# Four tensor-engine slots of the modulation product become sixteen transposed pieces on VectorE, and GpSimd's queue spreads the condition row

### What does this kernel compute?

```python
mod = jnp.einsum('bd,de->be', jax.nn.silu(c), w_mod[l]) + b_mod[l]        # w_mod: 1024 x 6144
mod_c = jnp.einsum('d,de->e', jax.nn.silu(c_ctx), w_mod[l]) + b_mod[l]
sh_a, sc_a, g_a, sh_f, sc_f, g_f = [m[:, None, :] for m in jnp.split(mod, 6, axis=-1)]
csh_a, csc_a, ... = jnp.split(mod_c, 6, axis=-1)

h = modulate(rmsnorm(x, norm_attn[l]), sh_a, sc_a)
hc = modulate(rmsnorm(xc, norm_attn[l]), csh_a, csc_a)
mix, mix_c = token_mixers(h, hc, ...)
x = x + g_a * mix
h2 = modulate(rmsnorm(x, norm_ffn[l]), sh_f, sc_f)
x = x + g_f * ec_moe(h2, w_router[l], w_gate[l], w_up[l], w_down[l])
return rmsnorm(x, norm_final)
```

### Which lines change?

M4 to M7 leave the stream and TensorE. Their columns 2048 to 4095 become sixteen more transposed pieces, so that `vector_mod` runs 32 times instead of 16, with the bytes read unchanged. Eleven pieces (0 to 10) lie in four rooms of 4 KB a partition that are free early (in `mo`, `lat`, `zz`) and are computed in the attention rounds, the others in the four rooms of before, some at new places up to `hT11`. The first eight pieces are the gate g_a, with columns permuted so that one small transfer turns them into a row; the transposes `modT1` of TensorE are gone, and shift and scale of the second norm now come out of `vector_mod` directly. `zb0`, `gA00` and `yaT0` on ScalarE wait until the early rooms have been read. The condition row is written out and spread by GpSimd's queue, behind its memset of the first rounds, where SyncE's queue did it at W5 and M1. Since four slots are gone, two of the later slots (C0, C1) are put into other buffers, and W9 to W11 take the ring buffers in another order.

```diff
 
-STREAM = (["W0", "W1", "W2", "W3", "W4", "M0", "WC", "W5", "M1", "W6", "M2", "W7", "M3", "W8", "M4", "W9", "M5",
-           "WA", "M6", "W10", "M7", "W11", "WB", "C0", "WO0", "C1", "WO1", "X2", "KU0",
+STREAM = (["W0", "W1", "W2", "W3", "W4", "M0", "WC", "W5", "M1", "W6", "M2", "W7", "M3", "W8", "W9",
+           "WA", "W10", "W11", "WB", "C0", "WO0", "C1", "WO1", "X2", "KU0",
            "X1", "X0", "QU", "KU1", "OUT0", "OUT1"]
           + [f"{m}{g}.{i}" for g in range(NG) for m in ("G", "U", "D") for i in range(4)])
 N_DENSE = STREAM.index("G0.0")
-LATE = {"C0": 0, "WO0": 4, "C1": 1, "WO1": 0, "KU0": 1, "X2": 4, "X1": 1, "X0": 0, "QU": 1, "KU1": 0, "OUT0": 2, "OUT1": 3}
+LATE = {"C0": 4, "WO0": 1, "C1": 4, "WO1": 0, "KU0": 1, "X2": 4, "X1": 1, "X0": 0, "QU": 1, "KU1": 0, "OUT0": 2, "OUT1": 3}
 EXPERT_CYCLE = [0, 1, 4, 5, 6, 7, 2, 3, 8]
...
 
-MOD_AFTER = {"qb1": 0, "cT": 1, "za0": 2, "za1": 3, "cO1": 4, "gA11": 5, "wa10": 6, "wa11": 7}
-
-
-KEPT_AFTER = {"za1": 0, "wa11": 1}
-
-
-N_VEC = 16
-VEC_AFTER = {"wa10": [0], "ybT1": [1], "cxT11": [2, 3, 4, 5], "wb00": [6, 7], "mT00": [8, 9], "wo00": [10, 11, 12, 13], "cc0": [14, 15]}
-
-
-VEC_LOADS = {"W9": [0, 1], "M7": [2, 3], "W11": [4, 5], "WO0": [6, 7, 8, 9], "C1": [10, 11], "WO1": [12, 13, 14, 15]}
+MOD_AFTER = {"qb1": 0, "cT": 1, "za0": 2, "za1": 3}
+
+
+N_VEC = 32
+GATE_VECS = 8
+EARLY_VECS = 11
+VEC_AFTER = {"kb1": [4, 5], "vb1": [6], "gA00": [10], "wa10": [11], "ybT1": [12], "cxT11": [13, 14, 15, 16], "wb00": [17, 18],
+             "mT00": [19, 20], "wo00": [21, 22, 23, 24], "cc0": [25, 26], "wo01": [27, 28, 29], "hT11": [30, 31]}
+VEC_BEHIND_ROUND = {1: [0, 1], 2: [2, 3], 6: [7, 8, 9]}
+
+
+VEC_LOADS = {"M0": [0, 1, 2, 3], "M1": [4, 5], "M2": [6, 7], "W7": [8, 9], "M3": [10], "W10": [12, 13, 11, 14],
+             "W11": [15, 16], "WB": [17], "C0": [18, 19, 20, 21], "WO0": [22, 23, 24], "WO1": [25, 26, 27, 28],
+             "X2": [29, 30, 31]}
 
 
...
         if name in MOD_AFTER:
             out.append(("mod", MOD_AFTER[name]))
-        if name in KEPT_AFTER:
-            out.append(("mod kept", KEPT_AFTER[name]))
+        if name == "za1":
+            out.append(("mod kept", 0))
         for k in VEC_AFTER.get(name, []):
             out.append(("vec", k))
         if name in ROUND_AFTER:
...
@@ -186,6 +189,8 @@
                 out.append(("turn", r - 1))
             if 0 <= r - 2:
                 out.append(("pv", r - 2))
+            for k in VEC_BEHIND_ROUND.get(r, []):
+                out.append(("vec", k))
         if name == "cO1":
             out.append(("ya", 0))
         if name == "gA11":
...
 
-        bias = [view(tabs, 3072, 512), view(lat, 1024, 512)]
-
-
-        vec_at = [view(vc, 3072, 1024), view(vc, 4096, 1024), view(vv, 0, 1024), view(pt, 0, 1024)]
+        bias = view(tabs, 3072, 512)
+
+
+        vec_rooms = [[view(mo, 0, 1024), view(mo, 1024, 1024), view(lat, 0, 1024), view(zz, 1024, 1024)],
+                     [view(vc, 3072, 1024), view(vc, 4096, 1024), view(vv, 0, 1024), view(pt, 0, 1024)]]
+        vec_at = [vec_rooms[k >= EARLY_VECS][k % 4] for k in range(N_VEC)]
 
 
         nfin = gG
...
@@ -787,25 +795,16 @@
                 if name == "W4":
                     released(eng, "W2")
                     eng.dma_start(tabs[:, 0:8 * CAUSAL], A["nsa_table"]).then_inc(nsa_table_in, 16)
-                    for i in range(2):
-                        eng.dma_start(bias[i], A["mod_bias"][:, 512 * i:512 * i + 512]).then_inc(bias_in[i], 16)
-                if name == "W5":
-
-                    eng.wait_ge(cond_ready, 1)
-                    eng.dma_start(cond_row.rearrange("o (p c) -> p (o c)", p=P), csil_col).then_inc(cond_row_out, 16)
-                if name == "M1":
-
-                    eng.wait_ge(cond_row_out, 16)
-                    eng.dma_start(csil_row, cond_row.to_broadcast([P, D])).then_inc(cond_row_in, 16)
-                if name == "WO0":
-
-                    eng.wait_ge(mod_kept, 2)
-                    for h in range(2):
-                        eng.dma_start(gate_row[:, 512 * h:512 * h + 512], mod[32 * h:32 * h + 1, :]).then_inc(gate_row_out, 16)
-                if name == "KU0":
-
-                    eng.wait_ge(gate_row_out, 32)
-                    eng.wait_ge(vec_used, 13)
+                    eng.dma_start(bias, A["mod_bias"]).then_inc(bias_in, 16)
+                if name == "W9":
+
+                    eng.wait_ge(vec_biased, 1)
+                    eng.dma_start(gate_row.rearrange("o (p c) -> p (o c)", p=P), mc[:, 0, 16:16 + GATE_VECS])\
+                       .then_inc(gate_row_out, 16)
+                if name == "X1":
+
+                    eng.wait_ge(gate_row_out, 16)
+                    eng.wait_ge(vec_used, 29)
                     eng.dma_start(gG, gate_row.to_broadcast([P, D])).then_inc(gate_row_in, 16)
                 if name == "W9":
 
@@ -813,12 +812,15 @@
                     eng.dma_start(cn, A["ctx"].rearrange("(t p) d -> p t d", p=P)).then_inc(ctx_in, 16)
                     eng.dma_start(post, A["norm_post"].to_broadcast([P, D])).then_inc(post_in, 16)
                 for k in VEC_LOADS.get(name, []):
-                    if k == 2:
+                    if k == 0:
+
+                        eng.wait_ge(u_split, 2)
+                    if k in (11, 14):
 
                         eng.wait_ge(pvs, len(UNITS))
                     if k >= 4:
                         eng.wait_ge(vec_used, k - 3)
-                    eng.dma_start(vec_at[k % 4], A["vecs"][k]).then_inc(vec_in[k % 4], 16)
+                    eng.dma_start(vec_at[k], A["vecs"][k]).then_inc(vec_in[k % 4], 16)
 
             for h in range(2):
                 for i in range(4):
...
@@ -965,11 +967,15 @@
                     elif name in ("za0", "za1", "zb0", "zb1"):
                         filled(eng, name)
                         dst = za if name[1] == "a" else zb
+                        if name == "zb0":
+                            eng.wait_ge(vec_used, 8)
                         act.activation(dst[:, int(name[2]), :], D_(name)[:, :], ACT.Tanh, scale=0.5)\
                            .then_inc(tanhs, 1)
                     elif name[:2] in ("gA", "gB"):
                         filled(eng, name)
                         t, h = int(name[2]), int(name[3])
+                        if name == "gA00":
+                            eng.wait_ge(vec_used, 10)
                         if name[:2] == "gB":
 
                             kept(eng, f"wa{t}{h}")
@@ -989,6 +995,8 @@
                     elif name[:3] in ("yaT", "ybT"):
 
                         filled(eng, name)
+                        if name == "yaT0":
+                            eng.wait_ge(vec_used, EARLY_VECS)
                         t = int(name[3])
                         copy((yaT if name[1] == "a" else ybT)[:, :, t * P:(t + 1) * P], D_(name)[:, :].rearrange("p (c s) -> p c s", c=4), None, 0.5)\
                             .then_inc(high_ready, 1)
...
@@ -1175,6 +1182,13 @@
             pool.memset(view(vc, 3520, 544), 0.0).then_inc(zeroed, 1)
             eng.wait_ge(zeroed, 1)
 
+            def spread_condition():
+
+                eng.wait_ge(cond_ready, 1)
+                eng.dma_start(cond_row.rearrange("o (p c) -> p (o c)", p=P), csil_col).then_inc(cond_row_out, 16)
+                eng.wait_ge(cond_row_out, 16)
+                eng.dma_start(csil_row, cond_row.to_broadcast([P, D])).then_inc(cond_row_in, 16)
+
             for n, (k, w) in enumerate([(0, 1), (1, 1), (2, 2), (6, 2), (4, 1), (8, 1), (5, 1), (9, 1), (10, 2), (12, 2),
                                         (14, 1), (15, 1), (4, 1), (5, 1)]):
                 if n == 10:
@@ -1196,6 +1210,7 @@
 
                     eng.wait_ge(blocks_ready, 2)
                     pool.memset(view(vc, 512, 512), 0.0).then_inc(zeroed, 1)
+                    spread_condition()
 
                     both = [t_.rearrange("p (a b) -> p a b", a=4) for t_ in (tabs[:, 0:8 * CAUSAL], A["moba_table"])]
                     for i in range(2):
...
@@ -1303,7 +1318,7 @@
                     turn(o[:, 0:P], ident[:, :])
 
             def shift_sums(name):
-                kept(eng, "modT1")
...
@@ -1547,8 +1562,6 @@
                 arrived(eng, f"M{n}")
                 if n == 0:
                     eng.wait_ge(cond_ready, 1)
-                if n % 4 == 0 and n:
-                    eng.wait_ge(mod_kept, n // 4)
                 w = slot(f"M{n}").rearrange("p (k n) -> p k n", k=2)
                 for k in range(2):
                     for j in range(4):
...
@@ -2198,13 +2211,15 @@
                 if k == 0:
                     eng.wait_ge(cond_row_in, 16)
                 eng.wait_ge(vec_in[k % 4], 16 * (k // 4 + 1))
-                dve.tensor_tensor_reduce(vec_at[k % 4], vec_at[k % 4], csil_row, 1.0, 0.0, ALU.mult, ALU.add,
-                                         mc[:, 0, 32 + k:33 + k]).then_inc(vec_used, 1)
```

(39 more changed lines are left out.)

### Where does the old version spend its time?

One profiled execution on the slowest core, in us unless ns is written; L12 is line 12 of the kernel. 1 busy time (PEld: TensorE's weight loads), 2 busy tenths in 40 slices (PEclk: granted clock), 3 DMA queues, 4 the chain that ended last, 5 costly groups with the idle time before them and its releaser, 6 DMA issues.

```text
span 630.1 us, 8828 instructions
## 1 busy us (share of the span) xinstructions
PE 570.1 (90%) x3510; PEld 372.6 (59%) x3510; DVE 298.8 (47%) x701; ACT 214.0 (34%) x453; POOL 38.9 (6%) x68
## 2 busy tenths in 40 slices
PE   8999999999999999999998999999989776665675
PEld 7998887778777877878773444455443411311232
DVE  3565677585668977865737765234220100100002
ACT  3345453554524523666247654131110100100002
POOL 2000000000000000010003433000000000000000
PEclk9999999999999999999999999998999986879998
DMA  8985866658699887436649423878999999999994
GB/s 352 346 281 217 342 256 247 264 225 334 267 368 426 298 316 266 160 135 254 237 209 371 145 87 134 318 268 292 399 429 430 426 425 429 426 424 430 427 418 194
DMA packets 23068, 193.36 MB, mean 307 GB/s; under 512 B 4210, under 2 KB 5618, under 8 KB 11252
## 3 DMA queue, kind: packets, MB, share of 16 engines
q1 hardware_dynamic: 21732, 190.11, 75.9%
q0 software_dynamic: 288, 1.57, 0.6%
q10 hardware_dynamic: 1008, 1.12, 0.6%
HBM read 191.21 MB, written 1.06 MB: 305 GB/s over the span
## 4 chain that ended last, share of the span: by engine, by line
PE 68%; DMA 18%; DVE 5%; ACT 3%; SPq 2%; issue 1%; POOL 1%; ACTq 0%; POOLq 0%; DVEq 0%
PE bank L1241 29%; DMA ring<-in_stream 17%; PE bank L1217 6%; PE bank L1905 5%; PE bank L1228 5%; PE bank L1841 2%; PE bank L1287 2%; PE bank L1769 2%; SPq L833 2%; PE bank L1704 2%; PE bank L1556 2%; PE bank L1827 2%; PE bank L1617 1%; PE bank L1951 1%; PE bank L1663 1%
## 5 line engine op out<-in xcount | busy, mean ns | idle before, releaser
L1241 PE MATMUL bank<-weight_parts,u_parts 128*128 128x512 f32 (+1 forms) x384 | 116.6, 386 | 0.8 <-DVE weight_parts L2217 0.4
L1241 PEld LDWEIGHTS bank<-weight_parts,u_parts 128*128 128x128 f32 x384 | 69.9, 188 | 17.1 <-issue 2.7
L2217 DVE TENSOR_TENSOR weight_parts<-ring,weight_parts 128x1024 fp32r<-128x1024 f32 x56 | 66.5, 1222 | 22.2 <-ACT weight_parts L859 20.2
L859 ACT ACTIVATE weight_parts<-ring 128x1024 fp32r<-128x1024 f32 x56 | 57.2, 1054 | 13.5 <-PE bank L1241 10.4
L1241 PE MATMUL bank<-weight_parts,x_parts 128*128 128x512 f32 (+1 forms) x128 | 48.3, 378 | 0.0
L1241 PE MATMUL bank<-u_parts,weight_parts 128*128 128x256 f32 x192 | 35.7, 285 | 0.3 <-DVE weight_parts L2217 0.3
L1193 POOL TENSOR_TENSOR small<-small 128x1 f32<-128x1 f32 (+1 forms) x14 | 8.5, 609 | 418.0 <-DVE small L2650 200.4
L921 ACT ACTIVATE sp<-sp,small 128x128 f32<-128x128 f32 (+1 forms) x48 | 21.3, 444 | 32.6 <-DVE small L2126 32.6
L1241 PEld LDWEIGHTS bank<-u_parts,weight_parts 128*128 128x128 f32 x192 | 30.2, 191 | 1.2 <-issue 1.1
L1141 ACT ACTIVATE sp<-bank 128x512 f32<-128x512 f32 x4 | 2.4, 598 | 77.1 <-PE bank L1905 77.1
L1241 PE MATMUL bank<-x_parts,weight_parts 128*128 128x256 f32 x96 | 27.1, 283 | 0.0
(11 more groups left out here) (367 smaller groups left out, 1066.3 us busy)
## 6 DMA issues: line engine op xcount, KB each, us to landing
ring<-in_stream SPq DMA_DIRECT2D x35, 2048.0 KB, 8.9
qk<-in_stream SPq DMA_DIRECT2D x9, 2048.0 KB, 13.4
parts<-in_stream SPq DMA_DIRECT2D x9, 2048.0 KB, 20.1
tabs<-in_stream SPq DMA_DIRECT2D x6, 2048.0 KB, 16.9
mo<-in_stream SPq DMA_DIRECT2D x5, 2048.0 KB, 27.3
vvc<-in_stream SPq DMA_DIRECT2D x5, 2048.0 KB, 30.5
ring<-in_stream SPq DMA_DIRECT2D x6, 1024.0 KB, 6.5
vvc<-in_vecs SPq DMA_DIRECT2D x12, 512.0 KB, 8.4
```

The costliest lines, as they stand in the source:

```text
L859: ins = act.activation(dst, src, ACT.Copy, scale=scale)
L1241: ins = pe_.matmul(o, lhs(a, d, i), rhs(b, d, i), start=(d == 0 and n == 0 and i == 0), stop=(d == chunks - 1 and n == 2 and i == len(outs ...
L2217: dve.tensor_tensor(quarter(low, name, q), quarter(slot(name), name, q), quarter(high, name, q).bitcast(F32), ALU.subtract).then_inc(split ...
```

### How long did it take before?

| | before |
|---|---|
| time, median of 3 (lowest to highest) | 631.42 us (630.79 to 632.36) |
| the profiled execution: time, span | 631.86 us, 630.1 us |
| PE busy | 570.1 us (90%), 3510 matmuls |
| PEld busy | 372.6 us (59%) |
| DVE busy | 298.8 us (47%), 701 instructions |
| ACT busy | 214.0 us (34%) |
| POOL busy | 38.9 us (6%) |
| DMA | 193.36 MB, mean 307 GB/s |
| chain that ended last | PE 68%, DMA 18%, DVE 5%, ACT 3% |

### What happened to the run time?

The edit cost 2.0% of the run time.

The changed kernel took 644.14 us (median of 4, 643.36 to 644.34), the kernel before 631.18 us beside it: a ratio of 1.0196, 95% interval 1.0177 to 1.0215. It is 13.0 us slower, where 627 us had been forecast. The profiled execution has a span of 641.9 us against 630.1 us, 11.8 us more.

What follows compares the result with a forecast made beforehand. TensorE was taken to set the time up to about 330 us, then the experts' transfers, moving forward by what the dense work saves. Removed slots -5.5 us, delayed splits +1 us: -4.5 us, so 627.0 us, range 623.0 to 631.5 us.

Steps and rivals of the forecast that it cites:

- the 5.55 us counted for those three: On the chain that ended last: removing three modulation slots from TensorE, 1.85 us each, saves 5.55 us.
- M4's removal: At 138.6 us, in a gap of the chain: TensorE would wait there for VectorE anyway, so nothing counted.
- the step on the transfers: Transfer queues: same bytes, only earlier, where queues have gaps; condition row no longer holds up SyncE's queue; no cost in the sum.
- The term for VectorE's order: VectorE, working in order: most added pieces fit into waits, but splits they delay make TensorE wait, 1 us.
- The other side that the prediction named: Half of VectorE's added 19.5 us before splits and norm steps, or a late piece transfer: +9.8 us, about 635.5 us; slower 0.12.
- that last case: On VectorE: a piece's transfer comes late and holds VectorE; one of two ways to about 635.5 us; slower 0.12.
- the early transfers: Piece transfers moved earlier, into a stretch where the queues still have gaps: same bytes, no cost in the sum.

### Why was the prediction wrong?

**What was right.** Four slots of 16 matmuls at 1.85 us left TensorE, three of them on the chain. From 166 us, where the changed kernel is 3.4 us behind, to 201 us, where it is 1.6 us ahead, the trace shows 5.0 us of the 5.55 us counted for those three. M4's removal gave nothing, as forecast: TensorE then waited 2.0 us for VectorE in its place.

**Where it failed: the step on the transfers.** The prediction said that the transfers move the same bytes, only earlier, into a stretch with gaps, and that SyncE's queue would be freer than before, since the condition row no longer holds it up. It priced bytes, not the order of issue. SyncE's queue issues in program order, and each transfer of a later piece waits there until VectorE has read the piece four places ahead of it. The change put piece 31's transfer in front of the weight slot KU0, and placed piece 27, on which that transfer waits, behind the first half of the norm of the first block's output. KU0 went out at 272.35 us instead of 250.92 and landed at 280.3; TensorE had come to it at 268 us and waited 12.2 us. This is the main cause of the loss of 13.0 us. With the transfer of piece 31 put behind KU0, and nothing else changed, the kernel took 634.7 us instead of 644.1. With the same blocking put into the kernel before, no work added and one piece of 1.2 us moved in front of the norm, it took 647.4 us instead of 631.7.

**The term for VectorE's order, 1 us, was too small.** The prediction took 1 us for splits that the pieces delay. Pieces 27 to 29 stand in front of the last steps of the norm of the second half and delay them by 3.4 us: with KU0 in time, the last step starts at 274.25 us with them in front and at 270.86 us without. In the changed kernel the wait for KU0 hid this; with KU0 in time it is most of a wait of TensorE of 4.7 us, where the kernel before had 1.2 us. Moving them away, together with the transfer of piece 21, brought 634.7 us down to 630.1. The Trainium skill, in "DVE: scalar operands, raw-bit mode, write accounting and state across instructions", section "Flops that outlive an instruction", says that VectorE's queue is one in-order queue; the trace of the changed kernel agrees, with the norm's next step at 274.16 us, right behind the third piece, which had started at 273.01 us.

**The other side that the prediction named.** It had 635.5 us, by half of the added 19.5 us in front of splits and norm steps, or by a piece's transfer that comes late and holds VectorE. The range ended at 631.5 us. What happened was the reverse of that last case: VectorE came late and held a piece's transfer, and that transfer held a weight slot. VectorE can carry the 19.5 us: with pieces 27 to 29 computed elsewhere (27 before the norm, 28 and 29 behind it) and the transfers of pieces 21 and 31 behind the slots that they had held, all 32 pieces on VectorE, the kernel took 630.1 us, 0.25% below the kernel before (interval 0.06% to 0.43%).

**Why even that is not 627 us.** The prediction put the early transfers at nothing, since the queues had gaps. At 120 us the changed kernel is 1.8 us behind already. In all six profiled executions of kernels with the early pieces TensorE waits for weight slots between 14 and 125 us, 1.0 to 2.4 us in all (in the changed kernel 0.8 us at WC and 0.2 us at M3, in the 630.1 us kernel 1.6 us together); in the two executions without them it never does. From the 48-matmul product near 13 us to the product near 120 us it takes 106.9 us in both executions without them and 108.1 to 109.6 us in the six with them. The transfers moved into this stretch (30 to 60 us: 321 GB/s against 241, 90 to 120 us: 261 against 184). No run took the early transfers away alone, so that they are the cause is argued, not shown. The other 0.6 us of the 1.8 is a later start, and it isn't the change's: the two executions whose first stretch is the same code have that 48-matmul product at 13.04 and at 14.15 us. At 144 us the clock falls in most executions, below. And in the profiled execution of the 630.1 us kernel (632.2 us, above its median) the lead of 0.9 us that it had at 298 us is gone at the end (621.89 against 621.94 us), where the experts' transfers set the time and two short groups of 16 matmuls ran at 2.88 and 3.55 us instead of 1.97. How much of this each costs in the median was not measured.

**The clock.** Behind the 12.2 us wait the product of 16 matmuls took 5.21 us, before it took 3.70; the granted clock was 0.50 of full speed from 275 to 280 us, while TensorE stood, which is the lower of its two levels, and 0.66 from 280 to 285 us. The same fall stands behind the 2.0 us wait at 140 us: 0.65 from 144 to 148 us in the changed kernel, and 7.38 us for a product of 5.73. The Trainium skill, in "TensorE: Matmul & The Clock Gate", section "HAM oscillation — how this bites in real kernels", describes this for a long wait for a transfer: it makes the clock drop, and the next matmuls start slow. The trace agrees for the 12.2 us wait, with 1.5 us. The wait at 140 us, for VectorE, is shorter than the waits that the section describes, and the clock fell there too, with 1.65 us; here the measurement decides.

### What carries over to other kernels?

When work on a slow buffer cycle moves to another engine, read the list of transfers of the issuing queue from the top: every wait in it stands in front of all that follows, so a transfer that waits for a late consumer belongs behind the ones that the bottleneck needs next. For each wait find the instruction that ends it and the time of that instruction; here piece 27's place in VectorE's list, compared with the 268 us at which TensorE needed KU0, would have shown it. And a slot of work that is off the chain may still keep an engine from waiting, so its removal brings nothing and can cost clock: M4's cost 1.6 us in four of five profiled executions, though filling its place again did not lower the median.

### What did the runs show of the hardware?

- TensorE's clock fell behind a wait of only 2.0 us, and not always: of five profiled executions with that wait four had 0.57 to 0.65 of the full clock from 144 to 148 us, one had 1.00. With 16 unread transposes in the wait it was 1.00 in the one execution profiled, and so it was in both executions in which the slot M4 ran there.
- A transfer issued earlier need not land much earlier: the 2 MB slot WO0 issued at 210.1 us took 14.5 us and landed near 224.6, issued at 220.4 us it took 7.9 us and landed near 228.3. At 210.1 us another 2 MB slot had gone out 3.6 us before it; that this is the reason was not tested.
- In SyncE's queue a transfer that waits holds the ones behind it: KU0 went out at 272.35 us behind a waiting 512 KB piece, and at 251.42 us with the two exchanged.
